# A streaming-encoder layer on eight cores: the transposes, state sums and own outputs of a scan tile grouped into one block each, and two output weight tiles fetched into space outside the ring

**Profile.** How to read it: one execution, slowest core, us unless ns; L and a number is a source line. 1 busy time by engine, 2 the same in 40 slices (tenths; PEclk the granted TensorE clock), 3 DMA queues, 4 the chain that set the end, 5 groups by cost and what they waited for, 6 DMA issues and landing times.

```text
span 262.7 us, 4410 instructions; the slowest of 8 cores (259.9 to 262.7 us)
## 1 busy us (share of the span) xinstructions
PE 253.3 (96%) x1689; PEld 237.1 (90%) x1689; DVE 218.2 (83%) x440; ACT 142.2 (54%) x223; POOL 18.0 (7%) x27
## 2 busy tenths in 40 slices
PE   7899999999999999999999999999999999999981
PEld 7788689999999999999999989999998998887861
DVE  1679956997999958897698799989988879599973
ACT  2768964754697531301314345145286858498663
POOL 3000000000000000000000000000420000023603
PEclk9999999999999999999999999999999999999997
DMA  5999624206600560264057047037027306999912
GB/s 149 283 318 340 233 85 160 82 0 171 197 34 0 170 208 28 79 163 159 0 177 226 0 136 256 9 92 273 37 74 201 129 7 213 299 301 343 287 72 80
DMA packets 11652, 39.87 MB, mean 152 GB/s; under 512 B 1264, under 2 KB 2032, under 8 KB 11632
## 3 DMA queue, kind: packets, MB, share of 16 engines
q1 hardware_dynamic: 11488, 39.54, 48.0%
q10 hardware_dynamic: 144, 0.07, 0.2%
HBM read 39.07 MB, written 0.52 MB: 151 GB/s over the span
## 4 chain that ended last, share of the span: by engine, by line
PE 83%; DMA 7%; DVE 4%; ACT 3%; SPq 1%; issue 0%; DVEq 0%
PE ps L710 14%; PE ps L712 13%; PE ps L711 13%; PE ps L760 11%; DMA w_raw<-w_tiles 7%; PE ps L930 5%; PE ps L775 4%; PE ps L774 4%; PE ps L776 4%; PE ps L916 3%; PE ps L1036 2%; PE ps L815 1%; PE ps L1038 1%; PE ps L1037 1%; PE ps L948 1%; DVE w_lo L1089 1%
## 5 line engine op out<-in xcount | busy, mean ns | idle before, releaser
L710 PE MATMUL ps<-h_hi,w_hi 128*128 128x346 f32 (+3 forms) x224 | 75.2, 336 | 0.0
L712 PE MATMUL ps<-h_hi,w_lo 128*128 128x346 f32 (+3 forms) x224 | 72.9, 325 | 0.0
L711 PE MATMUL ps<-h_lo,w_hi 128*128 128x346 f32 (+3 forms) x224 | 72.8, 325 | 0.0
L1089 DVE TENSOR_TENSOR w_lo<-w_raw,w_hi 128x1024 fp32r<-128x1024 f32 x42 | 51.3, 1237 | 5.7 <-ACT w_hi L431 5.6
L431 ACT ACTIVATE w_hi<-w_raw 128x1024 fp32r<-128x1024 f32 x42 | 42.7, 1049 | 5.4 <-DMA w_raw<-w_tiles 5.4
L710 PEld LDWEIGHTS ps<-h_hi,w_hi 128*128 128x128 f32 x224 | 42.2, 188 | 1.3 <-DVE h_lo L1097 0.9
L711 PEld LDWEIGHTS ps<-h_lo,w_hi 128*128 128x128 f32 x224 | 42.2, 188 | 0.3
L712 PEld LDWEIGHTS ps<-h_hi,w_lo 128*128 128x128 f32 x224 | 42.1, 188 | 0.4
L515 ACT ACTIVATE xs<-xr,prm 128x694 f32<-128x694 f32 (+1 forms) x16 | 13.2, 823 | 50.6 <-DVE xr L1133 50.6
L760 PE MATMUL ps<-h_own,w_raw 128*128 128x130 f32 (+2 forms) x288 | 37.3, 285 | 0.0
L760 PEld LDWEIGHTS ps<-h_own,w_raw 128*128 128x128 f32 x288 | 35.8, 190 | 0.0
(11 more groups left out here) (187 smaller groups left out, 377.1 us busy)
## 6 DMA issues: line engine op xcount, KB each, us to landing
w_raw<-w_tiles SPq DMA_DIRECT2D x61, 512.0 KB, 5.3
x_in<-x_chunk SPq DMA_DIRECT2D x2, 940.0 KB, 15.4
x_in<-x_chunk SPq DMA_DIRECT2D x2, 684.0 KB, 10.6
more_raw<-w_tiles SPq DMA_DIRECT2D x2, 512.0 KB, 8.8
x_in<-x_chunk SPq DMA_DIRECT2D x4, 228.0 KB, 7.4
w_raw<-w_tiles SPq DMA_DIRECT2D x2, 256.0 KB, 8.4
pg<-post_g SPq DMA_DIRECT2D x1, 512.0 KB, 11.3
x_tm<-x_own SPq DMA_DIRECT2D x1, 512.0 KB, 12.2
```

The lines of the kernel that those rows point to most:

```text
L710: mm(dst, hi, h_hi[:, k, a:a + w], start=(k == 0), stop=False)
L711: mm(dst, hi, h_lo[:, k, a:a + w], start=False, stop=False)
L712: last = mm(dst, lo, h_hi[:, k, a:a + w], start=False, stop=(k == KD - 1))
L1089: eng.tensor_tensor(halves("lo", s), halves("raw", s), halves("hi", s).bitcast(F32), ALU.subtract).then_inc(wlo_dve, 1)
```

**Starting point.**

| | before |
|---|---|
| median of 3 runs | 264.15 us (262.81 to 264.69) |
| profiled execution's own time | 264.41 us |
| its span (slowest core, core 1) | 262.7 us; other cores 259.9 to 261.4 us |
| TensorE busy | 253.3 us, 96% of the span |
| VectorE busy | 218.2 us, 83% |
| ScalarE busy | 142.2 us, 54% |
| 100 to 125 us | TensorE 25.00 us of 25, VectorE 21.47, granted clock 1.00, DMA share 0.36 |
| 175 to 200 us | TensorE 25.00 us of 25, VectorE 23.13, granted clock 1.00, DMA share 0.45 |
| 200 to 225 us | TensorE 25.00 us of 25, VectorE 22.18, granted clock 1.00, DMA share 0.47 |
| 225 to 250 us | TensorE 25.00 us of 25, VectorE 21.45, granted clock 1.00, DMA share 0.99, 307 GB/s |
| 250 to 263 us | TensorE 6.17 us of 13, VectorE 7.13, granted clock 0.89, DMA share 0.18 |

**Task.**

```python
def hybrid_mixer(h, ...):                       # h: RMS-normalised input, D_MODEL = 1024
    proj = jnp.einsum('bld,dn->bln', h, w_in)
    (a_b, a_c, a_x, a_z, b_z, b_x, b_bm, b_cm, b_dt, c_a, c_g, c_z) = jnp.split(proj, IN_SPLITS, axis=-1)
    y_a = a_b * causal_dwconv(a_c * a_x, conv_a_w) * jax.nn.silu(a_z)                       # 512 channels
    xbc = jax.nn.silu(causal_dwconv(jnp.concatenate([b_x, b_bm, b_cm], axis=-1), ssm_conv_w, ssm_conv_b))
    xs, bs, cs = jnp.split(xbc, [D_B, D_B + SSM_GROUPS * SSM_STATE], axis=-1)
    y_b = ssd_scan(xs, bs, cs, b_dt, dt_bias, a_log, d_skip)                                # 1024 channels
    y_b = rmsnorm(y_b * jax.nn.silu(b_z), ssm_norm_g)
    u = causal_dwconv(c_a * jax.nn.sigmoid(c_g), conf_conv_w, conf_conv_b)                  # 31 taps
    y_c = jax.nn.silu(layernorm(u, conf_ln_g, conf_ln_b)) * jax.nn.silu(c_z)                # 512 channels
    return jnp.einsum('blm,md->bld', jnp.concatenate([y_a, y_b, y_c], axis=-1), w_out)
# output: h + rmsnorm(mixer(rmsnorm(h, pre_g)), post_g); 16 meta tokens ahead of 1024 tokens, float32
```

**Patch.** The nine transposes of a scan tile stand in one block and go to three banks instead of taking turns in one; the eight state sums stand in one block, and the two own outputs in another. From round 4 on the blocks stand behind the first, second and third chunk; in rounds 2 and 3 the transposes stand behind the third chunk and the others among the halo tiles; round 1 stays as it was. The output tiles `OUT0` and `OUT0 + 1` leave the ring: they are loaded in rounds' order ahead of `("x", 6)` and `("x", 7)` into space of `h_own` and `e_all` and rounded into `xr0` and `rbc`. ScalarE's and VectorE's programs are reordered to suit.

```diff
+FIRST_UNITS = 4
+MORE = {OUT0 + SLOTS + j: j for j in range(2)}
+EXTRA = {OUT0 + j: j for j in range(2)}
+SPLIT = [t for t, tile in enumerate(TILES) if tile[0] not in HALO and t not in EXTRA]
+RING = [t for t in range(len(TILES)) if t not in MORE and t not in EXTRA]
...
+    extra_raw = [at(f"extra_raw{j}", o, [P, D]) for j, o in enumerate((HO0, E0))]
+    extra_lo = [at(f"extra_lo{j}", o, [P, D], F32R) for j, o in enumerate((HO0, E0))]
+    extra_hi = [at(f"extra_hi{j}", o, [P, D], F32R) for j, o in enumerate((XR0, RB0))]
...
+    def turned_at(n, r, rows, i=0, m=1):
+
+        bank = bT if n == 0 else (bT, bS, bY)[r]
+        a = HALF - P if n and r == 2 else P * i
+        return ps[0:rows, bank, a:a + P * m]
...
         for t in range(2, len(TILES)):
-            load_w(t)
+            if t == TI["x", 6]:
+                eng.wait_ge(h_done, len(HALO_TILES))
+                load_extra(OUT0)
+            if t == TI["x", 7]:
+                eng.wait_ge(y_done, HPG // 2)
+                load_extra(OUT0 + 1)
+            if t not in EXTRA:
+                load_w(t)
...  (ScalarE)
+        def round_extra(t):
+
+            eng.wait_ge(*loaded(t))
+            if t == OUT0:
+                eng.wait_ge(conv_done, N_B + 1)
+            else:
+                eng.wait_ge(l_evac, len(LONG))
+            act(halves("hi", t), halves("raw", t), ACT.Copy).then_inc(ehi_done, 1)
...
+            if n >= FIRST_UNITS:
+                scale_own(n - 1)
+                split_until(x + (4 if n == N_B - 1 else 3))
+            if n == N_B - 1:
+                round_extra(OUT0)
...
             first_tap(2 + n, 0, xr[n % 2], xs[n % 2])
             if n == 1:
                 exps(2)
+            if n >= FIRST_UNITS:
+                state_copy(n - 1)
...
             first_tap(2 + n, 1, xr[n % 2], xs[n % 2])
-            scale_own(n - 1)
-            state_copy(n - 1)
+            if n < FIRST_UNITS:
+                scale_own(n - 1)
+                state_copy(n - 1)
...  (TensorE)
-        def turn(n, r):
-
-            if r == 0:
+        def turn(n, rs=range(3)):
+
+            if n:
                 eng.wait_ge(silu_done, 3 + n)
-            if n == 0 and r == 0:
-                eng.wait_ge(cb_ready, 1)
-            if r:
-                eng.wait_ge(expanded, 2 * n + r)
-            elif n:
+                eng.wait_ge(expanded, 2 * n)
                 eng.wait_ge(own_scaled, n)
-            for i in range(4 if r < 2 else 1):
-                a, w = TOK_TILES[4 * r + i]
-                last = eng.transpose(ps[0:w, bT, P * i:P * (i + 1)], xs[n % 2][:, a:a + w], ident[:])
-            last.then_inc(turned, 1)
+                eng.wait_ge(state_copied, n)
+                eng.wait_ge(y_read, n)
+            if n == N_B - 2:
+                eng.wait_ge(csd_done, 1)
+            for r in rs:
...
+                for i in range(4 if r < 2 else 1):
+                    a, w = TOK_TILES[4 * r + i]
+                    last = eng.transpose(turned_at(n, r, w, i), xs[n % 2][:, a:a + w], ident[:])
+                last.then_inc(turned, 1)
...
             long_chunk(x, 0)
             if n == 1:
                 broadcast_cum(2)
-            turn(n - 1, 0)
+                turn(0, [0])
+            elif n >= FIRST_UNITS:
+                turn(n - 1)
...
             long_chunk(x, 1)
-            turn(n - 1, 1)
...
+            if n == 1:
+                turn(0, [1])
+                broadcast_cum(3)
+            elif n >= FIRST_UNITS:
+                add_state(n - 1)
...
             long_chunk(x, 2)
-            turn(n - 1, 2)
-            if n == 1:
-                add_state(n - 1, 0)
-            add_state(n - 1, 1)
+            if n == 1:
+                turn(0, [2])
+                add_state(0)
+            elif n >= FIRST_UNITS:
+                own_y(n - 1)
+            else:
+                turn(n - 1)
             for i, t in enumerate(GROUP[n]):
...
+                if 1 < n < FIRST_UNITS:
+                    if i == 1:
+                        add_state(n - 1)
+                    if i == 2:
+                        own_y(n - 1)
...
-                if i == (1 if t[0] in HALO else 3):
-                    own_y(n - 1)
...  (VectorE)
+        def rest_extra(t):
+
+            eng.wait_ge(ehi_done, EXTRA[t] + 1)
+            eng.tensor_tensor(halves("lo", t), halves("raw", t), halves("hi", t).bitcast(F32), ALU.subtract).then_inc(elo_done, 1)
...
-            expand(n - 1, 0)
+            if n == 1 or n >= FIRST_UNITS:
+                expand(n - 1, 0)
+            if n >= FIRST_UNITS:
+                expand(n - 1, 1)
...
             evac_long(("x", n), 2)
...
+            if n >= FIRST_UNITS:
+                finish_y(n - 1)
+            elif n > 1:
+                expand(n - 1, 0)
+                expand(n - 1, 1)
...
-                if i == (1 if t[0] in HALO else 3):
+                if n == 1 and i == 1 or 1 < n < FIRST_UNITS and i == 3:
                     finish_y(n - 1)
-            if n >= 4:
-                conf_some(10)
+            if n > 1:
+                conf_some(10 if n >= 4 else 5)
```

More of the change, by code:

```diff
@@ L72 @@
 SI = {t: i for i, t in enumerate(SHORT)}
-SPLIT = [t for t, tile in enumerate(TILES) if tile[0] not in HALO]
+MORE = {OUT0 + SLOTS + j: j for j in range(2)}
+EXTRA = {OUT0 + j: j for j in range(2)}
+SPLIT = [t for t, tile in enumerate(TILES) if tile[0] not in HALO and t not in EXTRA]
 POOL_LO = set()
-MORE = {OUT0 + SLOTS + j: j for j in range(2)}
+RING = [t for t in range(len(TILES)) if t not in MORE and t not in EXTRA]
 PRM = {}
@@ L126, in hybrid_mixer_kernel @@
     e_all = new("e_all", [P, HEADS, P])
-    sq_b = at("sq_b", E0, [P, N_B, P])
     ea = new("ea", [P, N_B, P])
@@ L140, in hybrid_mixer_kernel @@
     HW = KC - 1 + OWN
+    HO0 = top[0]
     h_own = new("h_own", [P, KD, HW])
@@ L160, in hybrid_mixer_kernel @@
     later = at("later", Z0 + NT * HEADS * 6, [P, NT, HEADS])
+    XR0 = top[0]
     xr = [new(f"xr{b}", [P, KS - 1 + L]) for b in range(2)]
+    sq_b = at("sq_b", XR0 + size([P, KS - 1 + L]), [P, N_B, P])
     XS0 = top[0]
@@ L166, in hybrid_mixer_kernel @@
     c_own = new("c_own", [P, GROUPS, OWN])
+    RB0 = top[0]
     rbc, rbc2 = new("rbc", [P, L]), new("rbc2", [P, KA - 1 + OWN])
+    extra_raw = [at(f"extra_raw{j}", o, [P, D]) for j, o in enumerate((HO0, E0))]
+    extra_lo = [at(f"extra_lo{j}", o, [P, D], F32R) for j, o in enumerate((HO0, E0))]
+    extra_hi = [at(f"extra_hi{j}", o, [P, D], F32R) for j, o in enumerate((XR0, RB0))]
     xd0 = new("xd0", [P, 2, P])
@@ L193, in hybrid_mixer_kernel @@
     bT, bS, bY = 5, 6, 7
+    y_own, y_state, conf_stat = (ps[:, bY, P * i:P * (i + 1)] for i in range(3))
+    def turned_at(n, r, rows, i=0, m=1):
+        bank = bT if n == 0 else (bT, bS, bY)[r]
+        a = HALF - P if n and r == 2 else P * i
+        return ps[0:rows, bank, a:a + P * m]
     def prm_col(name, j=0, n=1):
@@ L210, in hybrid_mixer_kernel @@
     more_in = [sem(f"more_in{j}") for j in range(len(MORE))]
+    extra_in = [sem(f"extra_in{j}") for j in range(len(EXTRA))]
+    ehi_done, elo_done = map(sem, ("ehi_done", "elo_done"))
     first_hi, first_lo = map(sem, ("first_hi", "first_lo"))
@@ L240, in turn_of @@
     def turn_of(t):
-        return t if t < OUT0 + SLOTS else t - len(MORE)
+        return RING.index(t)
     def slot(t):
@@ L247, in loaded @@
     def loaded(t):
-        return (more_in[MORE[t]], 16) if t in MORE else (w_in[slot(t)], 16 * (turn_of(t) // SLOTS + 1))
+        if t in MORE:
+            return more_in[MORE[t]], 16
+        if t in EXTRA:
+            return extra_in[EXTRA[t]], 16
+        return w_in[slot(t)], 16 * (turn_of(t) // SLOTS + 1)
     def free_for(t):
@@ L253, in free_for @@
             return used(TI[("x", N_B - 1)])
-        held = turn_of(t) - SLOTS
-        return used(held)
+        return used(RING[turn_of(t) - SLOTS])
     def halves(kind, t):
+        if t in EXTRA:
+            return {"raw": extra_raw, "lo": extra_lo, "hi": extra_hi}[kind][EXTRA[t]][:].rearrange("p (h c) -> p h c", h=2)
         if t in MORE:
@@ L264, in lo_ready @@
     def lo_ready(t):
+        if t in EXTRA:
+            return elo_done, EXTRA[t] + 1
         mine = t in POOL_LO
@@ L319, in load_w, with load_extra @@
             eng.dma_start(halves("raw", t), w_tiles[t].rearrange("p (h c) -> p h c", h=2)).then_inc(loaded(t)[0], 16)
+        def load_extra(t):
+            eng.dma_start(halves("raw", t), w_tiles[t].rearrange("p (h c) -> p h c", h=2)).then_inc(loaded(t)[0], 16)
         def load_x(c, h):
@@ L586, in scale_own @@
                 cols = slice(HD * h, HD * (h + 1))
-                ins = act(xd[n % 2][:, h, cols], ps[:, bT, cols], ACT.Copy, scale=dt[:, NPT, 2 * n + h:2 * n + h + 1])
+                ins = act(xd[n % 2][:, h, cols], turned_at(n, 2, P)[:, cols], ACT.Copy, scale=dt[:, NPT, 2 * n + h:2 * n + h + 1])
             ins.then_inc(own_scaled, 1)
@@ L627, in _ @@
             split_until(x + 2)
-            if n == 1:
```

(142 more changed lines are left out.)

**Predicted.** The prediction took TensorE to bound the kernel wherever the change acts. From 264.15 us it took 1.0 us of waits won and added 0.3 us of new waits, giving 263.4 us, between 261.8 and 265.1.

**Effect.** The edit hardly moved the run time (-0.33%).

The changed kernel takes 263.18 us (median of 22 runs, 262.16 to 263.88) against 263.88 us for the kernel before in as many runs. The ratio, which leaves out one run of the kernel before that took 297.75 us, is 0.9967, 95% interval 0.9955 to 0.998: 0.87 us less of 264.15 us, with 0.53 to 1.19 inside the interval. That lies inside the forecast range (261.8 to 265.1) and near its 263.4.

What follows compares the result with a forecast made beforehand.

Steps and rivals of the forecast that it cites:

- TensorE bounds; a break of its stream is free: Wherever the change acts, TensorE is busy 253.3 of 262.7 us; one block of transposes instead of three saves about 0.
- The tiles help since the weight transfer is late: Near the end, two output tiles fetched sooner spare about 3.4 us of DMA time; a 10.81 us transfer wait goes.
- Only the 1.0 us of counted waits can be won: Near the end, waits for low parts of output weights go; TensorE then bounds, so the gain is 1.0 us.
- 0.3 us of new waits, in the two rounds among the halo tiles: In two rounds grouped among halo tiles, VectorE has about 1.8 us for evacuation and scaled copies; 0.3 us allowed.
- The strongest way to the other side: VectorE late: TensorE stands 0.6 us in each of seven rounds, about 267.4 us; slower by over 1% had chance 0.08.

**Why the prediction was right in size and wrong in cause.**

**The cause.** The main cause of the 0.87 us is that VectorE finishes the remainders of the output weights sooner. Before the change TensorE stood still three times in the output stage, 0.85 us in all, until a remainder was ready; after it, 0.03 us at most. From its first step on the last own outputs to its last remainder VectorE runs without a hole, and the output stage ended 17.0 us after that first step on every core with a full clock and no late transfer (core 0 shown):

| kernel | VectorE's first step on the own outputs, us into the stage | output stage, us | difference |
|---|---|---|---|
| before | 9.31 | 26.30 | 16.99 |
| two remainders left out, all transfers kept | 8.83 | 25.85 | 17.02 |
| grouping alone | 8.84 | 25.84 | 17.00 |
| two early tiles alone | 8.80 | 25.81 | 17.01 |
| changed kernel, last own outputs put back | 8.60 | 25.62 | 17.02 |
| two early tiles and the last own outputs sooner | 8.35 | 25.36 | 17.01 |
| after | 8.16 | 25.18 | 17.02 |

In the last two rows TensorE has no such stand left: its products follow the last remainder at their usual distance, and both engines end together. There the table does not tell which of the two sets the end, and VectorE in its turn waits 1.2 us for TensorE's transposes of the gate ahead of its closing run (after, core 0).

With 1 MB of weight transfers left out and VectorE's work kept, the stage stayed at 26.30 to 26.32 us on seven of eight cores. With 2.4 us of VectorE's work left out and the transfers kept, it fell to 25.85. The first cut the transfers, the second the work, and only the second moved the typical core.

**The steps of the gain.** Taking the two tiles early gives 26.30 to 25.81. The last own outputs one output tile sooner give 25.81 to 25.36, as VectorE no longer waits for them (drawn as 0.37 us idle; its start comes 0.44 sooner). The rest of the grouping gives 25.36 to 25.17 in this stage, but nothing is saved by it: 0.11 is one transpose that moved into the last round, and 0.08 is where the stage is cut, as a first output product that follows transposes is drawn that much early (0.31 to 0.32 us to the next start in place of 0.23). It makes the last round 28.08 in place of 27.77 us; taken with it the grouping of transposes and state sums costs 0.12 us. Last round and output stage together: 54.07 before, 53.13 with the two small parts, 53.26 with the whole change. Whether these 0.12 us show in the time is open: the ratios are 0.9961 for the two small parts (0.9934 to 0.9987) and 0.9967 for the whole change (0.9955 to 0.998). The grouping alone shortened the output stage by 0.46 us and lengthened the last round by 0.31, and its ratio was 1.000.

**Point by point.**

- "TensorE bounds; a break of its stream is free": the second half is right. With the grouping alone rounds 3 to 6 keep their lengths within 0.04 us, and four transposes or nine take 0.11 us each. The first half is right for the rounds and not for the output stage, where TensorE stood still for VectorE.
- "The tiles help since the weight transfer is late": this is the step that failed. It was read from the chain of the slowest core, where a transfer landed at 251.64 us. That core did lose more, an output stage of 27.62 us against 26.30, and its ScalarE waited for transfers. On six of the other seven the stage was 26.30 to 26.32 us, and VectorE's remainders alone ended TensorE's stands. The prediction took the one core's chain for the kernel. Late transfers were also cured: with the two tiles early none of 32 cores in four such kernels at full clock, the changed one among them, ended over 0.1 us late, while with the grouping alone three of eight did. What this is worth in the time can be bounded roughly from the spans of the timed runs. The median core's span averaged 260.8 us before (52 runs) and 260.1 after (22), 0.7 less; the slowest core's 262.3 and 261.3, 1.0 to 1.1 less. So 0.3 us or so of the slowest core's gain is not the typical core's, with means that are uncertain by 0.1 to 0.2 us. With the 1 MB of transfers left out, in 10 runs, the median core stayed at 260.8 us and the slowest was at 262.0, which is a difference of the same size and within its noise.
- "Only the 1.0 us of counted waits can be won": the size was near, by luck. The typical core had no wait in the output stage that the view of waits counts, and yet stood 0.85 us in three places, seen as longer distances between starts (0.51 us in place of 0.23). Of 1.13 us gained in the stage, 0.82 are these stands, 0.11 is a transpose that moved out and 0.08 is the place of the cut; the last 0.1 were not traced. The core with 1.0 us counted was 2.45 us longer than after. Matrix busy time was 26.18 of 26.30 us, weight-load busy time 22.18. The Trainium skill, Perfetto Trace Analysis, Identifying the Most-Contended Engine, holds that matmul busy share is not a good measure of how close a kernel is to roofline, because pipelined instructions look smaller in the trace, and points to MFU (the share of the peak arithmetic that a kernel does) and the busy share of weight loads instead. The trace agrees that the busy share misleads, but here it looked too full and not too small: 26.18 of 26.30 us hid most of 0.85 us. The weight-load share, 84% before and 88% after (22.08 of 25.18), did move with the gain.
- "0.3 us of new waits, in the two rounds among the halo tiles": the place was wrong, and that the size was near is luck. Those rounds, 2 and 3, kept 22.06 and 22.02 to 22.04 us. The prediction gave VectorE about 1.8 us there, as the time of the two halo tiles between transposes and state sums; 1.8 us is one such tile, and the two take 3.58, so VectorE had twice the time. The last round grew by 0.31 us: 0.11 for the transpose that moved in, and a new wait of 0.2 us where the gate's activation comes late behind VectorE's taps. With the grouping alone the gate is on time and the first output product is 0.25 us late instead; with the two early tiles alone the round keeps its 27.77.
- The strongest way to the other side, 0.6 us of standing in each of seven rounds: none came. The two rounds before the last took 20.42 and 21.35 us, as before.
- Sum: forecast -1.0 + 0.3 = -0.7 us; measured -1.13 + 0.31 = -0.82 us on the typical core, -0.87 in the time. Both terms stand for other things than the prediction said.

**What to carry to other kernels.**

When TensorE looks full, look at the distances between starts of equal products, not at idle time: three stands of 0.23 to 0.39 us did not show in the view of waits. Add up two distances at a change of kind: behind a block of transposes the next product is drawn 0.08 us early (0.03 behind the last transpose and 0.32 ahead of its successor, in place of 0.11 and 0.23), and that is no loss. Then look for the engine that feeds it whose queue has no hole up to the end, and ask where that run starts; here moving one small block of TensorE ahead of one output tile moved the end by 0.45 us, and preparing two weight tiles earlier by 0.49. Read a chain on a typical core too, as the slowest one may be slow for a reason of its own.

**What the runs showed that I had not expected.**

- The end of the output stage kept 17.0 us, within 0.02, from VectorE's first step on the last own outputs in seven kernels, on cores with different transfers; in the two fastest of them TensorE no longer stood for it.
- One kernel (two early tiles, own outputs sooner) took 26.21 to 26.24 us for its output stage on cores where the granted clock averaged 0.95 in it, and 25.36 at 1.00: 0.85 us more. The clock has two levels, 1.2 and 2.4 GHz, so 0.95 means the lower one for a part of the stage.
- Weight transfers held up single cores only: 27.62 us of output stage on one core beside 26.30 on its neighbours, by the same program. Why on that core is open.
